# Hybrid SSD / attention / PEER backbone on one core: SSD output of five tiles moved between the units of the first expert stage

### What is the reference?

```python
# SSD output, per tile: y (128 x 2048), z (128 x 2048), out_w (2048 x 1024)
x = x + g1 * (rmsnorm(y * silu(z), norm_g) @ out_w)
# expert stage, per tile and head
q = modulate(x) @ w_q                      # (128 x 1024) @ (1024 x 256)
s = q . sub_keys; s_top, i_top = top_k(s, 16)
best_s, best_i = top_k(s_top[0] + s_top[1], 16)
gate = softmax(best_s)
act = gelu(dot(h, u_tab[best_i]))          # 16 rows of 1024 for every token
x = x + g2 * sum(gate * act * v_tab[best_i])
```

### What was edited?

- The scan stage stores y of each tile to DRAM as its backward pass finishes it.
- The SSD output stage is gone. Its work for tile 0 stands at the head of the first expert stage; tiles 1 to 5 are five jobs of three units each. In a job's first unit y and z are multiplied and half of y is turned; in the second the other half is turned and 11 of 16 steps of the projection follow, one ahead of each expert; in the third the last 5, the scaling, the residual and the store.
- While the jobs run the 8 MB query weights' place in SBUF holds the output weights. Query weights for the first 24 units (three tiles) are loaded as 1 MB slices into two slots; after the last job all 8 MB are loaded once.
- Both expert stages have a ring of 6 slots, one hT buffer and one PSUM bank for query, its transpose and the scores, where they had 8 slots, two buffers and three banks.

```diff
-SLOTS = 8
+SLOTS = 6
+OUT_UNITS = 3
+STREAMED = 3
...
         def _(sp):
             sp.dma_start(a[:], ins["a_log"].partition_broadcast(P)).then_inc(small_in, 16)
             sp.dma_start(dsk[:], ins["ssd_d"].partition_broadcast(P)).then_inc(small_in, 16)
+            for i in range(NT, NS):
+                c = steps[i][1]
+                sp.wait_ge(y_read, (i + 1) * GROUPS)
+                sp.dma_start(k.y[c], y[:, c, :]).then_inc(y_stored, 16)
+            sp.wait_ge(y_stored, 16 * NT)
 
...
-def peer_stage(k, layer, tiles, src, dst, final):
+def peer_stage(k, layer, tiles, src, dst, front):
...
+    final = not front
+    NSTREAM = STREAMED * PH if front else 0
+    JOBS = tiles if front else 0
 
     with ExitStack() as ctx:
         sb = sbuf(ctx, nc)
...
+        if front:
+            y, yT = sb("so_y", [P, DI]), sb("so_yT", [P, MX, P])
+            gate, ng = sb("so_gate", [P, D]), sb("so_ng", [P, MX])
+            oss, osd, ors = sb("so_ss", [P, 2]), sb("so_sd", [P, 2]), sb("so_rs", [P, 2])
+            head_wq = sb("pe_head_wq", [P, 2, KD * 2 * P])
         wq, keys = sb("pe_wq", [P, PH * KD * 2 * P]), sb("pe_keys", [P, HC * NKEYS])
+        h, hT = sb("pe_h", [P, 2, D]), sb("pe_hT", [P, KD, P])
         gain, sc, sh = sb("pe_gain", [P, D]), sb("pe_sc", [P, D]), sb("pe_sh", [P, D])
...
+            def load_y(t):
+
+                if t:
+                    sp.wait_ge(o_stored, 16 * t)
+                sp.dma_start(y[:], k.y[t]).then_inc(y_in, 16)
+                if t:
+                    sp.wait_ge(o_full, t)
+                sp.dma_start(yT[:].rearrange("p (n a) c -> p n (a c)", n=4), k.z[:, t].rearrange("n p c -> p n c")).then_inc(z_in, 16)
+                if t == LAT:
+                    sp.wait_ge(o_read, LAT)
+                if t in (0, LAT):
+                    sp.dma_start(gate[:], k.mods[0, t // LAT, 2 * D:3 * D].partition_broadcast(P)).then_inc(gate_in, 16)
+
+            def load_residual(t):
+                sp.wait_ge(o_turned, 4 * (t + 1))
+                sp.dma_start(y[:, 0:D], ins["x_all"][t]).then_inc(xo_in, 16)
+
+            def store_mixed(t):
+                sp.wait_ge(o_added, t + 1)
+                sp.dma_start(src[t], y[:, 0:D]).then_inc(o_stored, 16)
+
+            def load_head(u):
+
+                if u >= 2:
+                    sp.wait_ge(projected, u - 1)
+                at = (u % PH) * KD * 2 * P
+                sp.dma_start(head_wq[:, u % 2, :], ins["peer_q_w"][layer][:, at:at + KD * 2 * P]).then_inc(head_wq_in[u % 2], 16)
+
...
+            if front:
+                load_y(0)
+                sp.dma_start(ng[:], ins["ssd_norm_g"]).then_inc(ng_in, 16)
+                for q_ in range(4):
+                    sp.dma_start(w_out[:, 4 * q_:4 * q_ + 4, :], ins["ssd_out_w"][:, 4 * q_:4 * q_ + 4, :]).then_inc(w_in[q_], 16)
+                load_residual(0)
+            else:
+                load_x(0)
+            sp.dma_start(gain[:], ins["norm_ffn_g"][layer].partition_broadcast(P)).then_inc(gain_in, 16)
+            load_mods(0)
+            if front:
+                load_head(0)
+                load_small()
+                load_head(1)
+                store_mixed(0)
+                sp.wait_ge(o_stored, 16)
+                load_x(0)
+                load_y(1)
+            else:
+                load_wq()
+                load_x(1)
+            load_g2(0)
+            if final:
+                sp.dma_start(fg[:], ins["final_norm_g"].partition_broadcast(P)).then_inc(fg_in, 16)
+            if front:
+                for u in range(2, 5):
+                    load_head(u)
+            for i in range(U):
+                job, third = i // OUT_UNITS + 1, i % OUT_UNITS
+                if i + 5 < NSTREAM:
+                    load_head(i + 5)
+                if job < JOBS and third == 1:
+                    load_residual(job)
+                if job < JOBS and third == 2:
+                    store_mixed(job)
+                    if job + 1 < JOBS:
+                        load_y(job + 1)
+                    if job == 1:
+                        sp.wait_ge(o_stored, 32)
+                        load_x(1)
+                    if job + 1 == JOBS:
+                        load_wq()
+                if i and i % PH == 0:
+                    store_out(i // PH - 1)
...
-                if u < PH:
+                if u < NSTREAM:
+                    pe.wait_ge(head_wq_in[u % 2], 16 * (u // 2 + 1))
+                elif u < NSTREAM + PH:
                     pe.wait_ge(wq_in[head], 16)
                 if head == 0:
                     pe.wait_ge(hT_ready, 2 * (t + 1))
                 if u >= 1:
-                    pe.wait_ge(q_read, u)
+                    pe.wait_ge(scores_read, u)
                 for kt in range(KD):
                     at = head * (KD * 2 * P) + kt * 2 * P
-                    mm = nc.tensor.matmul(k.ps[:, 0, 0:2 * P], hT[:, t % 2, kt, :], wq[:, at:at + 2 * P],
+                    moving = head_wq[:, u % 2, kt * 2 * P:(kt + 1) * 2 * P] if u < NSTREAM else wq[:, at:at + 2 * P]
...
+            def mix_out(t, m):
+
+                if t == 0 and m % 4 == 0:
+                    pe.wait_ge(w_in[m // 4], 16)
+                if m == 0:
+                    pe.wait_ge(o_copied, 4 * (t + 1))
+                for b in range(2):
+                    mm = nc.tensor.matmul(k.ps[:, 1 + b, :], yT[:, m, :], w_out[:, m, b * BANK:(b + 1) * BANK], start=m == 0, stop=m == MX - 1)
+                if m == MX - 1:
+                    mm.then_inc(o_full, 1)
...
                 for e in range(E):
-                    if i % PH == 4 and t + 1 < tiles and e in (2, 5):
-                        turn_h(t + 1, (e - 2) // 3)
+                    if i % PH == 4 and t + 1 < tiles and e in (10, 14):
+                        turn_h(t + 1, (e - 10) // 4)
+                    if job < JOBS:
+                        if third == 0 and e in (10, 12):
+                            turn_y(job, (e - 10) // 2)
+                        if third == 1 and e in (0, 2):
+                            turn_y(job, 2 + e // 2)
+                        if third == 1 and e >= 5:
+                            mix_out(job, e - 5)
+                        if third == 2 and e < 5:
+                            mix_out(job, 11 + e)
...
                 t, unit = i // PH, i % PH
+                job, third = i // OUT_UNITS + 1, i % OUT_UNITS
                 for e in range(E):
+                    if job < JOBS:
+                        if third == 0 and e in (5, 7):
+                            gate_y(job, (e - 5) // 2)
+                        if third == 0 and e in (13, 15):
+                            copy_yT(job, (e - 13) // 2)
+                        if third == 1 and e in (2, 4):
+                            copy_yT(job, 2 + (e - 2) // 2)
+                        if third == 1 and e == 5:
+                            mean_out(job)
+                        if third == 1 and e == 10:
+                            invert_out(job)
+                        if third == 2 and e == 7:
+                            scale_out(job)
+                        if third == 2 and e == 8:
+                            add_residual(job)
                     n = i * E + e
                     take_dot(n)
...
-            ssd_output_stage(k, wide, ins["x_all"], x1)
-            k.end_stage()
         for layer in range(2):
-            peer_stage(k, layer, tiles, src, dst, layer == 1)
+            peer_stage(k, layer, tiles, src, dst, layer == 0)
```

More of the change, by code:

```diff
@@ L59, in __init__ @@
         self.z = scratch("z_scratch", [4, NT, P, BANK])
+        self.y = scratch("y_scratch", [NT, P, DI])
         self.xs = [scratch(f"x_scratch{i}", [NT, P, D]) for i in range(3)]
@@ L506, in ssd_scan_stage @@
         y_full, y_read, s_full, s_read = k.sem("sc_y_full"), k.sem("sc_y_read"), k.sem("sc_s_full"), k.sem("sc_s_read")
-        off_full, off_read = k.sem("sc_off_full"), k.sem("sc_off_read")
+        off_full, off_read, y_stored = k.sem("sc_off_full"), k.sem("sc_off_read"), k.sem("sc_y_stored")
         block = ctx.enter_context(nc.Block())
@@ L781, in _ @@
                     nc.vector.tensor_tensor(y[:, c, cols], y[:, c, cols], k.ps[:, 3 + G % 2, :], ALU.add).then_inc(y_read, 1)
[L784 to L912, removed]
@@ L945, in peer_stage @@
         diag = sb("pe_diag", [P, NDIAG, P])
-        total, x, g2 = sb("pe_total", [P, D]), sb("pe_x", [P, 2, D]), sb("pe_g2", [P, D])
+        x, g2 = sb("pe_x", [P, 2, D]), sb("pe_g2", [P, D])
         if final:
@@ L962, in peer_stage @@
         h_turned, hT_ready = k.sem("pe_h_turned"), k.sem("pe_hT_ready")
+        if front:
+            y_in, z_in, w_in, gate_in, ng_in = k.sem("so_y_in"), k.sem("so_z_in"), [k.sem(f"so_w_in{q}") for q in range(4)], k.sem("so_gate_in"), k.sem("so_ng_in")
+            xo_in, o_gated, o_squared, o_meaned, o_rooted = k.sem("so_x_in"), k.sem("so_gated"), k.sem("so_squared"), k.sem("so_meaned"), k.sem("so_rooted")
```

(162 more changed lines are left out.)

5 lines of the change are left out of this document (1 added, 4 removed).

### What does the profiler show before the change?

How to read it: one execution, slowest core, us unless ns; L and a number is a source line. 1 busy time by engine, 2 the same in 40 slices (tenths; PEclk the granted TensorE clock), 3 DMA queues, 4 the chain that set the end, 5 groups by cost and what they waited for, 6 DMA issues and landing times. The chain is left out here.

```text
span 4951.5 us, 44233 instructions
## 1 busy us (share of the span) xinstructions
PE 4247.2 (86%) x13470; PEld 2075.0 (42%) x13470; DVE 2835.5 (57%) x6696; ACT 1873.2 (38%) x5308; POOL 1596.3 (32%) x1414
## 2 busy tenths in 40 slices
PE   5999899978888888888888886999868888888887
PEld 3665366433433334333343332446533333333332
DVE  2331298236666666666666664206456666666665
ACT  1110265014444444444444443105234444444443
POOL 0000175004444444444444442000034444444443
PEclk8999899989999999999999998999989999999999
DMA  4542000449999999999999997200199999999998
GB/s 192 192 175 100 24 1 1 161 167 420 420 420 419 418 419 414 415 409 419 417 411 419 416 414 319 79 28 2 68 378 419 420 420 418 415 413 418 414 415 349
DMA packets 218686, 1515.00 MB, mean 306 GB/s; under 512 B 25464, under 2 KB 26424, under 8 KB 47824
## 3 DMA queue, kind: packets, MB, share of 16 engines
q0 software_dynamic: 184320, 1342.26, 65.7%
q1 hardware_dynamic: 34128, 169.91, 8.9%
HBM read 1495.20 MB, written 16.88 MB: 305 GB/s over the span
## 5 line engine op out<-in xcount | busy, mean ns | idle before, releaser
L1069 PE MATMUL ps<-pe_ring,pe_diag 128*128 128x512 f32 x5120 | 2489.2, 623 | 489.2 <-ACT pe_diag L1137 481.3
L1024 POOL DMA_INDIRECT pe_ring<-in_peer_uv,pe_ids x1280 | 1388.7, 1085 | 2677.2 <-PE ps L1069 1744.1
L1279 DVE CUSTOM_DVE_ANT_0 pe_ring<-pe_ring,pe_h 128x1024 f32<-128x1024 f32 x1280 | 1568.5, 1225 | 1077.8 <-DMA pe_ring<-in_peer_uv,pe_ids 1077.7
L1069 PEld LDWEIGHTS ps<-pe_ring,pe_diag 128*128 128x128 f32 x5120 | 926.1, 194 | 1898.0 <-ACT pe_diag L1137 1077.0
L1129 ACT ACTIVATE pe_act<-pe_dot 128x1 f32<-128x1 f32 x1280 | 259.5, 203 | 1708.1 <-DVE pe_dot L1279 1706.2
L1137 ACT ACTIVATE pe_diag<-ident,pe_weight 128x128 f32<-128x128 f32 x1280 | 513.8, 401 | 41.9
L1133 ACT ACTIVATE pe_weight<-pe_act,pe_gates 128x1 f32<-128x1 f32 x1280 | 377.3, 295 | 46.6 <-ACT pe_act L1129 0.4
L1039 PE MATMUL ps<-pe_wq,pe_hT 128*128 128x256 f32 x1280 | 293.2, 383 | 1.6 <-ACT pe_hT L1154 1.6
L1039 PEld LDWEIGHTS ps<-pe_wq,pe_hT 128*128 128x128 f32 x1280 | 245.3, 192 | 67.8 <-issue 37.7
L371 PE MATMUL ps<-y 128*128 128x512 f32 (+1 forms) x768 | 256.1, 492 | 6.9 <-DMA y<-in_w_xbc 6.9
L371 PEld LDWEIGHTS ps<-y 128*128 128x128 f32 x768 | 145.6, 192 | 113.2 <-issue 97.0
(11 more groups left out here) (211 smaller groups left out, 3754.3 us busy)
## 6 DMA issues: line engine op xcount, KB each, us to landing
ip_wz<-in_ada_w SPq DMA_DIRECT2D x20, 2048.0 KB, 8.1
pe_ring<-in_peer_uv,pe_ids POOLq DMA_INDIRECT x1280, 15.4
pe_wq<-in_peer_q_w SPq DMA_DIRECT2D x16, 1024.0 KB, 18.8
y<-in_w_xbc SPq DMA_DIRECT2D x24, 512.0 KB, 5.0
ada_w<-in_ada_w SPq DMA_DIRECT2D x4, 2048.0 KB, 13.6
ip_wz<-in_w_z SPq DMA_DIRECT2D x4, 2048.0 KB, 7.8
so_w<-in_ssd_out_w SPq DMA_DIRECT2D x4, 2048.0 KB, 18.5
ap_w<-in_w_qk SPq DMA_DIRECT2D x16, 512.0 KB, 3.4
```

What stands on the lines that cost most here:

```text
L1024: pool.indirect_dma_start(out=ring[:, n % SLOTS, :], out_offset=None, in_=ins[f"peer_uv{layer}"], in_offset=bass.IndirectOffsetOnAxis(ap=i ...
L1069: mm = nc.tensor.matmul(k.ps[:, 3 + 2 * (t % 2) + b, :], diag[:, n % NDIAG, :], ring[:, n % SLOTS, D + b * BANK:D + (b + 1) * BANK], start ...
L1279: V.tensor_tensor_reduce(out=ring[:, n % SLOTS, 0:D], in0=ring[:, n % SLOTS, 0:D], in1=h[:, t % 2, :], scale=1.0, scalar=0.0, op0=ALU.mult ...
```

### What were the times without the change?

| | before |
|---|---|
| median of 3 runs | 4959.06 us (4953.43 to 4960.52) |
| the profiled execution, its own time | 4953.23 us |
| its span in the profile | 4951.5 us |
| PE busy | 4247.2 us (86%) |
| DVE busy | 2835.5 us (57%) |
| ACT busy | 1873.2 us (38%) |
| POOL busy | 1596.3 us (32%) |
| DMA, software queue (gathers) | 1342.26 MB, 65.7% of 16 engines |
| DMA, hardware queue | 169.91 MB, 8.9% |

### What was expected?

Gathers (DMA share 1.01 at 419 GB/s) were taken to bound the expert stages, with TensorE nearly full. Front -141, five jobs +125, later weights +30 and ring +30 gave +44 us: 5000 us predicted, range 4945 to 5060.

### Faster or slower?

Slower: a run takes 0.73% more time than it did.

| | before | changed |
|---|---|---|
| median of 3 runs | 4959.06 us | 4993.38 us (4990.65 to 4997.68) |
| ratio, 95% interval | 1 | 1.0073 (1.005 to 1.0096) |
| the profiled execution, its span | 4951.5 us | 4995.9 us |
| DMA, hardware queue | 169.91 MB | 207.66 MB |

The change made the kernel slower by some 34 us (0.73%). Timed a second time beside the kernel before, it was 1.0059 (1.0046 to 1.0072).

A forecast was written before the change was run, and what follows sets the result against it.

The forecast's parts named there:

- Bytes: In the five jobs: 6.3 MB added per three units, at 419 GB/s 15 us of DMA.
- TensorE in bunches: Mixing bunched over sixteen experts: TensorE needs 64 us against 44 of DMA, some 10 hidden, 10 us more lost.
- The front: Before the first gather: five of six output tiles leave, first gather near 955 instead of 1096.6 us, gain 141 us.
- After the jobs: After the five moved output tiles: 8 MB of weights and four slices still to load, +30 us.
- The ring: Six slots leave 10.4 us in flight; projections eat the margin, some 1 us per unit of second expert stage, +30 us.
- the jobs: Five output tiles moved into the first expert stage cost +125 us, in DMA bytes and bunched mixing.
- The strongest case for the other side: Expert stages: six slots keep DMA fed, mixing overlaps without loss, only bytes count; 36 us faster, near 4923; faster: chance 0.18.

### Why was the prediction right, and where its terms were off?

The forecast was 5000 us, slower by 41 on the median of before, from a sum of +44 us; 4993.38 us were measured, +34. That the total came so near is in part luck, as two of its terms were off in opposite directions (below). What decided it came out as forecast: work moved under a stage whose DMA is already full is not hidden, it is paid there in bytes and in TensorE time.

**The main cause.** Taking five output tiles off the front gained 147.7 us; putting them as five jobs of three units into the first 15 units (240 gathers) of the expert stage cost 141 us, and the reloaded query weights and the last slices afterwards 32 us more. (Against the kernel before with a ring of six and no other change: 748.8 against 607.8 us for the first 240 gathers, 1388.4 against 1356.7 for the rest of the stage.) With 1.0 us for the ring in that stage, 5.6 in the second expert stage and 1.1 between the stages this is the +32.7 us between the profile of the kernel before and the second one of the changed kernel (4951.5 and 4984.2 us). The 141 us have three parts, each shown by a run or by rows:

- *Bytes, 72 us.* With 14 of 16 mixing steps of each moved tile left out the first 240 gathers still took 689.0 us, 81 more than the 607.8 of the ring of six alone, with DMA at 411 to 422 GB/s all through the third job; 9 of those 81 us are the stall below. That is 14.4 us for a job; the prediction had 15, from 6.3 MB at 419 GB/s. With 22 of the 24 weight slices left out the first stage shrank by 36.1 us (2136.5 to 2100.4), less than the 55 us of 22 x 2.5: three of the slices load before the gathers are under way, and five in units that TensorE fills, which took the same 48.7 to 49.2 us without them.
- *TensorE in bunches, 59 to 60 us.* The mixing stood ahead of 16 consecutive experts of each 48. There TensorE was busy 49.00 of 49.00 us and DMA moved 322 GB/s instead of some 415; with 14 of 16 mixing steps left out the 15 units took 689.0 instead of 747.8 us, each job 11 to 12.5 us less, and the kernel's time against the one before fell from a ratio of 1.0073 (1.0059 the second time) to 0.995. The prediction had 10 us a job lost to this, the runs show 12. Only the total is shown: a more even spacing of the same steps was not run.
- *A stall of 9 us*, which the prediction did not have. The load of x of tile 1 was issued behind 2 MB of y and z, took 23.7 us to land, and held ScalarE for 17.1 us and with it TensorE. Issued ahead of them it landed in 8.2 us and the 15 units took 738.6 us instead of 747.8.

**The front: -141 forecast, -147.7 measured.** One tile ahead of the first gather instead of six, plus one 1 MB store at the end of the scan (5.4 us with the stores alone). In the first profile it was -138.2, which looks like the forecast, but 9 us are missing there by a dip of TensorE's clock at 394 us, which the second profile of the same kernel does not have.

**After the jobs: +30 forecast, +32 measured.** 8 MB of query weights and the last slices, at a DMA share of 1.01: the unit with the 8 MB load took 63.7 us, the one after it 41.8.

**The ring: +30 forecast, and this step failed.** The prediction held that six slots leave 10.4 us of flight for a gather that needs at least 8.0, so that each projection drains it. The second expert stage grew by 7.7 and 5.6 us in the two profiles of the whole change, and by 1.7 us (1308.1 to 1309.8) with the ring alone cut to six slots. The 10.4 us were right, as six slots gave a median of 10.4. What failed is the 8.0: the shortest landing time of the kernel before was taken for the time that a gather needs, but with six slots gathers landed in as little as 5.5 us, and DMA moved 415 GB/s from 1200 to 2960 us, against 416 with eight. So some 10 of the 15.4 us before were not time that the gather itself needed. In the timed runs the ring alone cost more, a ratio of 1.0022 (1.0013 to 1.0031) or 11 us, of which its profile has 2.7 in the expert stages and 7.0 between them, where the clock differed; either way it is far from 30 in the second stage. The remaining 4 to 6 us of the second stage may come from the one PSUM bank for query and scores or from the single hT buffer; neither was tried by itself.

So the outcome was hit with two errors that partly cancel: 23 us too many for the ring (30 against 1.0 and 5.6), 16 too few for the jobs (141 against 125: the stall and the deeper cost of bunching); the front gained 7 us more than forecast.

The strongest case for the other side had mixing without loss and a ring without cost, 4923 us. Its second half came true, its first did not: with 14 of 16 mixing steps left out, and so with hardly any mixing to hide, the kernel did come to 4937.55 us, faster than before.

With nearly all the mixing left out, SyncE's loads beside GpSimd's gathers moved 411 to 422 GB/s in sum through the third job, where gathers alone had moved 419, and the job of 48 gathers took 136 us instead of 120. That agrees with the Trainium skill, "DMA: Bandwidth & Descriptors", section "Issuing engines are not separate DMA queues", which says that transfers started by different engines run on the same 16 DMA engines and interleave.

The two profiles of the changed kernel had 0.54 and 1.00 of TensorE's clock granted over the same 20 us of work. The Trainium skill, "TensorE: Matmul & The Clock Gate", section "What's actually happening", says that one kernel shows a different number of matmuls at the low clock from run to run, by the phase of the activity monitor at the kernel's start. The trace agrees in that the low clock varies between runs of one program; that it is the phase, no run here shows.

### What carries over to other kernels?

Before moving a stage under another, add up both its bytes and its matmuls against the spare time of the host stage in the same stretch: here 15 us of DMA and 28.8 us of TensorE met 0 and 15 us of room in 120, so 148 us taken off the front cost 141 us in the units that took the work in, and 32 us after them. If two engines are both near full, look at how the guest's work is spaced; bunched, the two took turns at being full, which cost 12 us in every 148. Even spacing would be the thing to try; it was not run here. And do not put a small load that an engine's next instruction waits for behind large ones that are needed later: here 512 KB behind 2 MB cost 9 us.

### What did the runs show of the hardware?

- TensorE's granted clock fell to its lower level (0.5, 1.2 GHz) for some 20 us while the engine went from one run of matmuls to another with an idle gap of about 1 us, in five of eight profiles and not in the other three, one program showing both. The last matmul of the scan then started 8.9 to 10.4 us later (871.4 to 872.8 instead of 862.4 us), more than a quarter of the effect under study; a difference of this size between two profiles can lie outside the changed code, and the granted clock shows it.
- Gathers of 1 MB moved 416 GB/s with eight in the ring and 415 with six (1200 to 2960 us); the median landing time fell from 15.4 to 10.4 us, by the 5 us that two gathers take at 2.5 us each.
